# The router reads h instead of its normed rows

**Trace summary.** One profiled execution on the slowest core, in us unless ns is written; L12 is line 12 of the kernel. 1 busy time (PEld: TensorE's weight loads), 2 busy tenths in 40 slices (PEclk: granted clock), 3 DMA queues, 4 the chain that ended last, 5 costly groups with the idle time before them and its releaser, 6 DMA issues.

```text
span 864.2 us, 10856 instructions
## 1 busy us (share of the span) xinstructions
PE 765.3 (89%) x3884; PEld 591.1 (68%) x3884; DVE 475.4 (55%) x664; ACT 334.0 (39%) x519; POOL 276.3 (32%) x274
## 2 busy tenths in 40 slices
PE   4999999999999998999992699999999999999500
PEld 3877888998677777888882477776667777667300
DVE  5337122211456565635447477677777767777177
ACT  5520000001356676412221455555554554554032
POOL 0000000000277864421012235444444544452146
PEclk9999999998999999999995699999999999999855
DMA  8813010219910101136229469999999999993195
GB/s 314 300 44 97 1 49 7 86 49 122 242 38 26 34 30 61 62 106 266 88 86 377 149 227 362 378 365 367 371 351 354 356 374 353 367 364 127 51 394 207
DMA packets 47744, 172.88 MB, mean 200 GB/s; under 512 B 11714, under 2 KB 22227, under 8 KB 39124
## 3 DMA queue, kind: packets, MB, share of 16 engines
q1 hardware_dynamic: 38484, 155.51, 50.0%
q0 software_dynamic: 9216, 16.80, 5.4%
HBM read 161.52 MB, written 27.54 MB: 219 GB/s over the span
## 4 chain that ended last, share of the span: by engine, by line
PE 86%; DVE 5%; DMA 3%; issue 2%; ACT 2%; POOL 0%; SPq 0%; POOLq 0%; ACTq 0%; DVEq 0%
PE bank L368 17%; PE bank L369 17%; PE bank L370 17%; PE bank L1523 13%; PE bank L1383 5%; PE bank L1485 3%; PE bank L1364 3%; PE bank L1356 2%; PE bank L1333 2%; PE bank L1452 1%; DVE fin L1126 1%; DMA y_pair<-y_rows 1%; PE bank L1306 1%; PE bank L1508 1%; PE bank L1444 1%
## 5 line engine op out<-in xcount | busy, mean ns | idle before, releaser
L1081 DVE TENSOR_TENSOR gu_lo<-gu_raw,gu_hi 128x2048 fp32r<-128x2048 f32 x64 | 146.2, 2287 | 53.3 <-ACT gu_hi L728 53.2
L1168 POOL TENSOR_TENSOR bm<-mask,bias_g 128x384 f32<-128x384 f32 x64 | 57.8, 929 | 210.3 <-DMA mask<-c_mask 180.1
L728 ACT ACTIVATE gu_hi<-gu_raw 128x2048 fp32r<-128x2048 f32 x64 | 122.3, 1914 | 0.0
L368 PE MATMUL bank<-gu_hi,xgT_hi 128*128 128x512 f32 x256 | 116.5, 455 | 4.0 <-DVE xgT_lo L1087 4.0
L1523 PE MATMUL bank<-dn_raw,hidT 128*128 128x512 f32 x256 | 115.2, 593 | 1.3 <-DVE y_sb L1095 1.3
L370 PE MATMUL bank<-gu_hi,xgT_lo 128*128 128x512 f32 x256 | 102.1, 399 | 0.0
L369 PE MATMUL bank<-gu_lo,xgT_hi 128*128 128x512 f32 x256 | 102.1, 399 | 0.0
L1216 POOL TENSOR_TENSOR idx_y<-slot_all,zero_i 128x1 uint32<-128x1 uint32 x32 | 59.2, 1849 | 83.7 <-DVE y_sb L1095 83.7
L1523 PEld LDWEIGHTS bank<-dn_raw,hidT 128*128 128x128 f32 x256 | 46.2, 190 | 47.5 <-issue 47.4
L368 PE MATMUL bank<-xT_hi,w_hi 128*128 128x512 f32 x160 | 64.2, 401 | 11.8 <-DVE w_lo L848 11.8
L369 PE MATMUL bank<-xT_lo,w_hi 128*128 128x512 f32 x160 | 63.3, 396 | 0.0
(11 more groups left out here) (210 smaller groups left out, 1435.0 us busy)
## 6 DMA issues: line engine op xcount, KB each, us to landing
gu_raw<-w_gu SPq DMA_DIRECT2D x32, 2048.0 KB, 14.4
dn_raw<-w_dn SPq DMA_DIRECT2D x32, 1024.0 KB, 8.9
y_pair<-y_rows SPq DMA_DIRECT2D x8, 1024.0 KB, 13.5
w_raw<-w_in SPq DMA_DIRECT2D x6, 1024.0 KB, 5.7
xT_raw<-xT SPq DMA_DIRECT2D x8, 512.0 KB, 8.7
x_in<-x SPq DMA_DIRECT2D x8, 512.0 KB, 12.4
vk<-v_rows SPq DMA_DIRECT2D x32, 128.0 KB, 16.3
wo_raw<-w_out SPq DMA_DIRECT2D x16, 256.0 KB, 2.9
```

The costliest lines, as they stand in the source:

```text
L368: pe.matmul(dst, hi, rhi, start=first, stop=False)
L728: act.activation(gu_hi[h_at][:, 4 * j:4 * j + 4, :], gu_raw[r][:, 4 * j:4 * j + 4, :], ACT.Copy).then_inc(gu_hi_set, 1)
L1081: dve.tensor_tensor(gu_lo[r][:, 4 * j:4 * j + 4, :], gu_raw[r][:, 4 * j:4 * j + 4, :], gu_hi[h_at][:, 4 * j:4 * j + 4, :].bitcast(f32), AL ...
L1168: pool.tensor_tensor(bm[:, m % 3, :].rearrange("p (r w) -> p r w", w=KC), mask[:, q, :].rearrange("p (r w) -> p r w", w=KC), view, ALU.sub ...
```

**Timings so far.**

| | before |
|---|---|
| median of 3 runs | 866.36 us (865.14 to 866.49) |
| the profiled execution's own time | 866.4 us |
| its span | 864.2 us |
| TensorE busy | 765.3 us (89%) |
| VectorE busy | 475.4 us (55%) |
| ScalarE busy | 334.0 us (39%) |
| GpSimd busy | 276.3 us (32%) |
| stretch 400 to 445 us: TensorE busy, granted clock | 45.00 us, 1.00 |
| stretch 445 to 484 us: TensorE busy, granted clock | 14.64 us, 0.58 |
| stretch 520 to 600 us: TensorE busy, granted clock | 80.00 us, 1.00 |

**Reference program.**

```python
def rmsnorm(x, g):
    y = xf * lax.rsqrt(jnp.mean(xf * xf, axis=-1, keepdims=True) + RMS_EPS)
    return (y * g).astype(x.dtype)
...
h = h + hybrid_mixer(xn, ...)
hn = rmsnorm(h, norm_moe)
...
coarse = (xt @ w_rc) + b_rc          # xt = hn, 4 groups
fine = (xt @ w_rf) + b_rf            # 32 experts
# top-1 group, top-2 experts of it, then the experts' gated MLPs on hn
```

**Modification.** The router's weights are multiplied by the channel scale once, on GpSimd; TensorE transposes h itself; the token's norm is applied to the logits in the operation that adds the bias, one operation a tile. The routes of even and odd tiles go to bank 6 and bank 7, and a route waits until the logits of the tile two before it have been read. The normed rows are still computed and stored, one pass of the loop later.

```diff
@@ gpsimd
+            pool.wait_ge(router_in, 64)
+            pool.tensor_tensor(w_r[:], w_r[:], g_route.unsqueeze(2).broadcast_to([P, KD, NG + NF]), ALU.mult).then_inc(router_set, 1)
             for t in range(NT):
                 rms(ss_h[:, t:t + 1], h_sq, t + 1, h_rs, D)
@@ vector
+            def hT_copy(u):
+                dve.wait_ge(h_tr, 2 * u + 2)
+                if u >= 2:
+                    dve.wait_ge(r_done, u - 1)
+                dve.tensor_copy(hT[:, u % 2, 4:8, :].rearrange("p k n -> p (k n)"), bank[5][:, :]).then_inc(hT_set, 1)
+
+            def normed_rows(t):
+                dve.wait_ge(h_rs, t + 1)
+                if t >= 2:
+                    dve.wait_ge(hn_stored[t % 2], 16 * (t // 2))
+                dve.scalar_tensor_tensor(hn[:, t % 2, :], h[:, t, :], ss_h[:, t:t + 1], g_moe[:], ALU.mult, ALU.mult).then_inc(hn_set, 1)
+
+            def logits(t):
+                dve.wait_ge(r_done, t + 1)
+                dve.wait_ge(h_rs, t + 1)
+                n = NG + NF
+                dve.scalar_tensor_tensor(lg[:, t, :], bank[6 + t % 2][:, t * n:(t + 1) * n], ss_h[:, t:t + 1], b_r[:], ALU.mult, ALU.add).then_inc(lg_set, 1)
+
+            dve.wait_ge(router_in, 64)
             for t in range(NT + 1):
                 if t < NT:
                     h_rows(NT + t)
                 if t:
-                    u = t - 1
-                    dve.wait_ge(h_tr, 2 * u + 2)
-                    if u >= 2:
-                        dve.wait_ge(r_done, u - 1)
-                    dve.tensor_copy(hT[:, u % 2, 4:8, :].rearrange("p k n -> p (k n)"), bank[5][:, :]).then_inc(hT_set, 1)
-                if t < NT:
-                    dve.wait_ge(h_rs, t + 1)
-                    if t >= 2:
-                        dve.wait_ge(hn_stored[t % 2], 16 * (t // 2))
-                        dve.wait_ge(h_tr, 2 * (t - 1))
-                    dve.scalar_tensor_tensor(hn[:, t % 2, :], h[:, t, :], ss_h[:, t:t + 1], g_moe[:], ALU.mult, ALU.mult).then_inc(hn_set, 1)
+                    hT_copy(t - 1)
+                    normed_rows(t - 1)
+                if t >= 3:
+                    logits(t - 3)
+            logits(NT - 2)
+            logits(NT - 1)
             dve.memset(xg[:].rearrange("p a n -> p (a n)"), 0.0).then_inc(xg_zero, 1)
...
-            dve.wait_ge(r_done, NT)
-            dve.wait_ge(router_in, 64)
-            link(dve.tensor_tensor(lg[:], bank[6][:, 0:NT * (NG + NF)].rearrange("p (t n) -> p t n", n=NG + NF),
-                                   over_tiles(b_r[:], NG + NF), ALU.add))
+            dve.wait_ge(lg_set, NT)
             link(dve.tensor_reduce(c_max, lg[:, :, 0:NG], AX.X, ALU.max))
@@ tensor
-                def hn_T(u):
-                    pe.wait_ge(hn_set, u + 1)
+                def h_T(u):
+                    pe.wait_ge(h_set, NT + u + 1)
...
-                            last = pe.transpose(bank[4 + j][:, k * P:(k + 1) * P], hn[:, u % 2, d * P:(d + 1) * P], ident)
+                            last = pe.transpose(bank[4 + j][:, k * P:(k + 1) * P], h[:, u, d * P:(d + 1) * P], ident)
...
                 def route(u):
                     pe.wait_ge(hT_set_act, u + 1)
                     pe.wait_ge(hT_set, u + 1)
-                    pe.wait_ge(router_in, 64)
+                    pe.wait_ge(router_set, 1)
+                    if u >= 2:
+                        pe.wait_ge(lg_set, u - 1)
                     for k in range(KD):
-                        last = pe.matmul(bank[6][:, u * (NG + NF):(u + 1) * (NG + NF)], hT[:, u % 2, k, :], w_r[:, k, :],
+                        last = pe.matmul(bank[6 + u % 2][:, u * (NG + NF):(u + 1) * (NG + NF)], hT[:, u % 2, k, :], w_r[:, k, :],
                                          start=(k == 0), stop=(k == KD - 1))
...
                 if n == 1 and t >= 1:
-                    hn_T(t - 1)
+                    h_T(t - 1)
                 if n == 1 and t >= 2:
                     route(t - 2)
             route(NT - 2)
-            hn_T(NT - 1)
+            h_T(NT - 1)
             route(NT - 1)
```

More of the change, by code:

```diff
@@ L136, in build @@
         tri_ones = at("tri_ones", 2.6, [P, 2, P], bf16)
-        cols = at("cols", 3.7, [P, 20])
-        g_mix, g_merged, b_four = cols[:, 0:8], cols[:, 8:16], cols[:, 16:20]
+        cols = at("cols", 3.25, [P, 28])
+        g_mix, g_merged, b_four, g_route = cols[:, 0:8], cols[:, 8:16], cols[:, 16:20], cols[:, 20:28]
         half_neg = at("half_neg", 3.8, [P, 1])
@@ L210, in build @@
         hT = at("hT", 187, [P, 2, KD, P])
-        lg = at("lg", 80, [P, NT, NG + NF])
+        lg = at("lg", 184, [P, NT, NG + NF])
         c_d = at("c_d", 81.2, [P, NT, NG])
@@ L289, in build @@
         xr_loaded = [sem(f"xr_loaded{i}") for i in range(4)]
-        gmoe_in, router_in, filled = (sem(n) for n in ("gmoe_in", "router_in", "filled"))
+        gmoe_in, router_in, filled, router_set, lg_set = (sem(n) for n in ("gmoe_in", "router_in", "filled", "router_set", "lg_set"))
         h_sq, h_rs, hn_set, h_tr, hT_set, r_done = (sem(n) for n in ("h_sq", "h_rs", "hn_set", "h_tr", "hT_set", "r_done"))
@@ L723, in _ @@
                     act.wait_ge(h_set, NT + t + 1)
+                    if t:
+                        act.wait_ge(h_sq, t)
                     act.activation(junk_h[:], h[:, t, :], ACT.Square, accum_out=ss_h[:, t:t + 1]).then_inc(h_sq, 1)
@@ L1541 @@
     arrays["w_dn"] = np.ascontiguousarray(np.asarray(inputs["w_down"]).reshape(NF, 2, P, D).transpose(0, 2, 1, 3)).reshape(NF, P, 2 * D)
-    rows = [np.asarray(inputs[name]).reshape(-1, P) for name in ("norm_mix", "g_attn_out", "g_four_out", "b_four")]
+    rows = [np.asarray(inputs[name]).reshape(-1, P) for name in ("norm_mix", "g_attn_out", "g_four_out", "b_four", "norm_moe")]
     arrays["cols"] = np.ascontiguousarray(np.concatenate(rows, 0).T)
```

**After the run.** The kernel needs nearly the same time, 0.42% more.

The changed kernel takes 869.38 us (867.38 to 870.59, 11 runs), the one before in the same runs 865.20 us (863.31 to 866.77). The ratio is 1.0042, with a 95% interval of 1.0031 to 1.0052: slower by 3.6 us, between 2.7 and 4.5 (the two medians lie 4.2 us apart).

The account below looks back on a forecast made before the run. TensorE was taken to bound the output projection, then one chain to the first routing decision; its terms put the first reduction at 461.0 against 457.0, 4.0 later, giving 870.3 us, range 868.6 to 872.0.

Parts of the forecast that it names:

- Only the stretch between projection and first choice of experts matters, and behind it all shifts by the same amount: From near 445.5 us to the first routing decision: one chain; the expert stage behind starts earlier or later by the same amount.
- Route 6 starts late, behind the logits of tile 4: After the projection: these logits stand behind VectorE's copy and normed rows, so route 6 starts near 449.4, not at 448.2.
- The last route starts behind the copy, the normed rows and the logits of tile 5: Before route 7: copy 0.7, normed rows of tile 7 1.3, logits about 0.2, so it starts at 455.4.
- the end of the last transposes: On TensorE behind route 6, which ends near 451.4: the transposes take 1.4 to 1.9 and end at 453.1.
- The last route at the lower clock takes 3.6 us: Route 7 on TensorE: 3.6 us at the lower clock, ending at 459.0, its logits near 459.3.
- The forecast's way to the other side: After the projection: full clock, route 7 1.9, transposes 1.0, gather some 4 us shorter, giving 864.0 us; faster 4%.
- The memset goes from hidden to visible, 1.76 us: Memset of xg, before under the last route, now between the last logits and the first reduction, which moves to 461.0.
- Square, power and normed rows leave the way to the transposes, some 3.4 us: Ahead of the last tile's transposes: the change takes these three operations off the way, some 3.4 us.
- Weight loads move with the store of the last normed rows, and the gather meets the same traffic: At the first gather: loads stand behind that store and move about as much as the chain, so traffic stays the same.

**Why the prediction was right, and where it was off.**

What happened: the kernel became 3.6 us slower (2.7 to 4.5) because VectorE, which works in its program's order, does the logits of an earlier tile behind the normed rows of a later one, while TensorE's next route waits for just these logits, and because a memset that had run under the last route now stands behind it. (A route is TensorE's multiplication of one tile by the router's weights.) With the logits alone put ahead of the copy and the normed rows the kernel took 862.97 us, 0.9975 of the kernel before, where the change had 1.0042; with the memset alone put under the last route it took 864.92 us, 1.0006; with both 863.03 us, 0.9969. By the traces, counted from the end of the projection, the last route started 2.09 us late and the memset added 1.83 behind it, 3.92 in all, and 3.88 were left at the start of the experts. The 2.09 is made up of 1.03 that TensorE idled ahead of route 6, 1.40 that it idled longer than before ahead of the last route (2.23 against 0.83), and 0.27 for the last transposes, which took 1.68 against 1.41 as more of them ran at the lower clock, less the wait of 0.61 for the normed rows that was gone. The Trainium skill says on its page "TensorE: Matmul & The Clock Gate", under "Architectural detail: the array is 16× 32×32, not 1× 128×128", that VectorE and ScalarE are strict first-in, first-out engines; the trace agrees, where the logits of tile 4, whose route had ended 8.8 us earlier, were done only behind 1.27 us of normed rows.

- **Only the stretch between projection and first choice of experts matters, and behind it all shifts by the same amount.** Right for this pair: 3.92 at the first reduction, 3.88 at the experts' start, 3.71 at the first and at the last expert's output, 3.5 in the span, and the first gather took 6.59 us after and 6.58 before. It held by some luck: from the experts' start to the first expert's output the two kernels took 26.65 and 26.82 us, but the kernel with the norm applied at the end, in one bank, took 24.30 there, at a higher granted clock, with nothing changed in this part.
- **Route 6 starts late, behind the logits of tile 4.** Right: TensorE idled 1.03 us for them. The forecast had it some 3.9 us behind the start of the transposes of tile 6, and it was 3.78.
- **The last route starts behind the copy, the normed rows and the logits of tile 5.** Right in kind; 9.9 us behind the same point were forecast, 9.47 measured. The term that was too large is the end of the last transposes, put at 7.6 by taking them at 1.4 to 1.9 us behind a route that ended at 5.9; the route ended at 5.73, the transposes ran partly under its end, and they ended at 7.24. This error of 0.4 was offset by one behind it: the 0.38 us that VectorE stood idle ahead of the memset was in no term. So the reduction was forecast at 15.5 from that point and came at 15.42, closer than its terms.
- **The last route at the lower clock takes 3.6 us.** Right for this kernel: 3.60. It took 3.60 before too, so the clock's part in the slow-down is only the 0.27 us of the last transposes; what was not seen is how much hangs on TensorE's idle times: with those of the changed kernel filled by useless transposes, and nothing else changed, the route took 1.95 us and the kernel 865.80 us, 0.9999 of the kernel before. The forecast's way to the other side, with the full clock in the whole stretch, was put at 864.0 us with a first gather some 4 us shorter besides; the clock alone, run that way, only brings the kernel back to where it was, and the first gather took 6.24 to 6.78 us in all seven kernels.
- **The memset goes from hidden to visible, 1.76 us.** Right: 1.76 on the chain. With the idle 0.38 us ahead of it and what changed around it, it cost 2.03, measured against the kernel with the memset moved; from the last route's end to the reduction the change came to 1.83, as the last operation on the logits became shorter (0.46 us for all tiles before, 0.25 for one).
- **Square, power and normed rows leave the way to the transposes, some 3.4 us.** They left it, but 3.4 was never to be had, and this term is the one that the forecast put down without a check. In the trace of before TensorE came to the last transposes from routes 5 and 6 only at 450.02 us and had to wait 0.61 us for the normed rows. The forecast's sum didn't take the 3.4 as a gain, as it followed each engine's order to the end, and so it wasn't spoiled by it. What reading h can give is seen where the logits don't hold the route: the last route starts 1.1 us earlier than before and at the full clock, with the norm tile by tile (862.97 us) and with the norm at the end in one bank (863.43 us, 0.9984).
- **Weight loads move with the store of the last normed rows, and the gather meets the same traffic.** Right in number: counted from the start of the transposes of tile 6, the first load was issued at 5.48 us before and at 9.55 after, 4.07 later. That the start of the experts doesn't hang on it is shown by the kernel with the memset moved, where the load stayed at 9.63 and the experts started 2.25 us earlier.

The time forecast was 870.3 us, from 866.36 for the kernel before, which over more runs was 865.20; the difference forecast, 3.9 us, and the measured 3.6 agree within the interval. The second bank and the waits that guard it cost nothing measurable by themselves: they are still there in the kernel with the logits put ahead, 862.97 us, and gone in the one with the norm at the end, 863.43 us.

**What to carry to other kernels.**

When a chain is cut at one place, follow each engine's program order past the cut: a small operation that another engine now waits for has to stand ahead of the large ones that nobody waits for, and a filler such as a memset belongs ahead of the last thing waited for, and only where the wait is still long enough to hold it. Ask of every time "taken off the chain" how long the engine at its end really waited there; here it was 0.61 us of 3.4. A short wait on TensorE between thin pieces of work can cost more than itself, as what follows may run at the lower clock: here filling the gaps gave back 2.25 us.

**What the runs showed of the hardware.**

The clock. The busy times by stretch (window, its length, then busy us and instructions of PE, PEld, DVE, ACT and POOL, PEclk, DMA share, GB/s), first for the kernel before:

```profile
449.00:451.00 2.00, 1.39 (x13) 1.27 (x13) 1.28 (x1) 0.00 (x0) 0.26 (x1) 1.00 0.00 0
451.00:452.00 1.00, 1.00 (x7) 0.64 (x5) 0.00 (x0) 0.68 (x2) 0.00 (x0) 0.63 0.61 246
```

then for the changed kernel:

```profile
449.00:452.00 3.00, 3.00 (x23) 3.00 (x24) 0.00 (x0) 0.36 (x1) 0.37 (x1) 0.85 0.43 175
452.00:455.00 3.00, 0.77 (x5) 0.39 (x3) 2.21 (x4) 3.00 (x3) 0.00 (x0) 0.50 0.01 3
```

then for the one with the logits first:

```profile
449.00:452.00 3.00, 2.17 (x20) 1.96 (x19) 1.32 (x3) 1.64 (x2) 0.56 (x2) 1.00 0.44 178
452.00:455.00 3.00, 1.54 (x14) 1.42 (x13) 1.90 (x4) 2.56 (x2) 0.00 (x0) 0.96 0.45 175
```

and for the one with the idle time filled:

```profile
449.00:452.00 3.00, 3.00 (x29) 3.00 (x29) 0.83 (x2) 1.27 (x2) 0.00 (x0) 1.00 0.40 153
452.00:455.00 3.00, 2.51 (x24) 2.31 (x21) 1.38 (x3) 2.92 (x2) 0.00 (x0) 1.00 0.41 152
```

In the kernel before TensorE idled 0.61 us ahead of the last transposes, and while it worked on them the granted clock fell from full, 2.4 GHz, to half, 1.2 GHz, near 451.3; the idle 0.83 us ahead of the last route came only behind that, and the route took 3.60 us. In the changed kernel it idled for 1.03 us up to 449.00, and the clock fell near 451.1, again while TensorE was busy with the last transposes; the same route of 8 channel blocks took 1.95 us at the full clock and 3.60 at half of it. With the logits first TensorE didn't idle ahead of the transposes and idled 0.83 us just ahead of the last route, and the clock was full up to the route's end. It fell 1.2 us behind it, and 0.5 and 0.9 us behind it in the kernels with both edits and with the norm at the end, so these three had the last route done shortly before the clock fell; with the gaps filled the idle time was 0.49 us and the clock fell 2.0 us behind the route. The Trainium skill says in "TensorE: Matmul & The Clock Gate", "Part 1: The HAM clock gate", under "What's actually happening", that the clock is set by how busy the engine has been recently; these rows agree. In the changed kernel against the one with its gaps filled the lower clock cost 0.6 us in the transposes and 1.65 us in the route. So the length of one idle time doesn't tell by itself: the clock fell under the work right behind 0.61 us of it in the kernel before, and was full for the whole route behind 0.83 us in three others. What decides wasn't tried.

A memset of 128x2048 cost more than its own 1.76 us, as it started 0.38 us behind the operation ahead of it in all seven kernels: from the end of the last route to the first reduction it took 2.35 us with the memset between them and 0.32 us with it moved, so 2.03 for the memset.
